# TensorE passes four stage boundaries without a barrier and waits for the modulated rows' low parts instead

## The diff under test

TensorE's part of `even_in`, `mlp` and `fox_in` no longer waits for the end of the stage before on the other engines. In the first tile of these stages it waits instead, ahead of f = 0, for the low parts of all four token tiles, of the last one only f = 0 to 3, and ahead of f = 4 for the other half of the last tile. To this end ScalarE and VectorE make the last token tile in two halves: four scale-and-shift instructions, a high copy and a low subtraction of 128x512 each, twice. The other engines keep their barriers.

```diff
@@ -1708,21 +1708,36 @@
     mm.then_inc(*k.T.step("turned", s, t))
 
 
+def spread_parts(t):
+    return ((0, DK),) if t < XT - 1 else ((0, DK // 2), (DK // 2, DK))
+
+
 def spread_scalar(k, act, s, t, ut):
 
     act.wait_ge(*k.after("turned", s, t))
     act.wait_ge(*k.after("spread gains", s))
-    for f in range(DK):
-        act.activation(ut[:, t, f, :], k.PS[:, 4 * (f // 4) + t, (f % 4) * P:(f % 4 + 1) * P], ACT.Identity,
-                       scale=k.GPC[:, f:f + 1], bias=k.BPC[:, f:f + 1]).then_inc(*k.A.step())
-    act.wait_ge(*k.A.now())
-    act.activation(k.XH[:, :, t * P:(t + 1) * P], ut[:, t, :, :], ACT.Copy).then_inc(*k.A.step("u hi", s, t))
+    for a, b in spread_parts(t):
+        for f in range(a, b):
+            act.activation(ut[:, t, f, :], k.PS[:, 4 * (f // 4) + t, (f % 4) * P:(f % 4 + 1) * P], ACT.Identity,
+                           scale=k.GPC[:, f:f + 1], bias=k.BPC[:, f:f + 1]).then_inc(*k.A.step())
+        act.wait_ge(*k.A.now())
+        act.activation(k.XH[:, a:b, t * P:(t + 1) * P], ut[:, t, a:b, :], ACT.Copy).then_inc(*k.A.step("u hi", s, t, a))
 
 
 def spread_vector(k, dve, s, t, ut):
-    dve.wait_ge(*k.after("u hi", s, t))
     cols = slice(t * P, (t + 1) * P)
-    low(k, dve, k.XL[:, :, cols], ut[:, t, :, :], k.XH[:, :, cols], "u lo", s, t)
+    for a, b in spread_parts(t):
+        dve.wait_ge(*k.after("u hi", s, t, a))
+        low(k, dve, k.XL[:, a:b, cols], ut[:, t, a:b, :], k.XH[:, a:b, cols], "u lo", s, t, a)
+
+
+def unit_columns(k, pe, s, f):
+
+    if f == 0:
+        for t in range(XT):
+            pe.wait_ge(*k.after("u lo", s, t, 0))
+    elif f == DK // 2:
+        pe.wait_ge(*k.after("u lo", s, XT - 1, f))
 
 
 def finish_rows(k, dve, s):
@@ -1938,6 +1953,8 @@
         wh, wl = chunk_pair(k, pe, n)
         bank_free(name)
         for f in range(DK):
+            if name == "x0":
+                unit_columns(k, pe, 0, f)
             w = slice((int(name[1]) % 2 * DK + f) * P, (int(name[1]) % 2 * DK + f + 1) * P)
             mm = products(pe, k.PS[:, ring_bank(name), :], wh[:, w], wl[:, w], k.XH[:, f, 0:SEQ], k.XL[:, f, 0:SEQ], f == 0, f == DK - 1)
         mm.then_inc(*T.step("ev", name))
@@ -2473,6 +2490,8 @@
             if r >= 3:
                 pe.wait_ge(*k.after("relu", s, r - 3))
             for f in range(DK):
+                if r == 0:
+                    unit_columns(k, pe, s, f)
                 w = slice(((m % 2) * DK + f) * P, ((m % 2) * DK + f + 1) * P)
                 mm = products(pe, k.PS[:, r % 3, :], wh[:, w], wl[:, w], k.XH[:, f, 0:SEQ], k.XL[:, f, 0:SEQ], f == 0, f == DK - 1)
             mm.then_inc(*k.T.step("mlp1", s, r))
@@ -2645,6 +2664,8 @@
         if m >= 4:
             pe.wait_ge(*k.after("fox qk", m - 4))
         for f in range(DK):
+            if m == 0:
+                unit_columns(k, pe, 2, f)
             w = slice(((m % 2) * DK + f) * P, ((m % 2) * DK + f + 1) * P)
             mm = products(pe, k.PS[:, m % 4, :], wh[:, w], wl[:, w], k.XH[:, f, 0:SEQ], k.XL[:, f, 0:SEQ], f == 0, f == DK - 1)
         mm.then_inc(*k.T.step("fox", m))
@@ -3108,6 +3129,9 @@
           "even_in": even_in_gpsimd}
 
 
+UNBARRED = [("tensor", "even_in"), ("tensor", "mlp"), ("tensor", "fox_in")]
+
+
 def stage_list():
 
     return ([("pool",), ("route", 0, XT + 1), ("moe", 0), ("latent",), ("attend",), ("attout",),
@@ -3270,7 +3294,7 @@
             if f is None:
                 prog.mark("end", n, kind)
                 continue
-            if n and st[0] not in ("route", "latent", "enter"):
+            if n and st[0] not in ("route", "latent", "enter") and (kind, st[0]) not in UNBARRED:
                 for other in ("scalar", "vector", "tensor", "gpsimd"):
                     if other != kind:
                         eng.wait_ge(*k.after("end", n - 1, other))
```

## What the kernel has to compute

```python
for layer in range(DEPTH):                                   # DEPTH = 2
    shift, scale, gate = ada_mod(c, ada_w[layer, 0], ada_b[layer, 0])
    u = x * (1.0 + scale) + shift                            # modulated rows
    y = even_mixer(u, ...) if layer == 0 else fox_attention(u, ...)   # both begin with u @ w_in
    x = layer_norm(ALPHA * x + gate * y, ...)
    shift, scale, gate = ada_mod(c, ada_w[layer, 1], ada_b[layer, 1])
    u = x * (1.0 + scale) + shift                            # modulated rows
    y = jnp.square(jax.nn.relu(u @ w1 + b1)) @ w2 + b2
    x = layer_norm(ALPHA * x + gate * y, ...)
```

## Baseline

| what | value |
|---|---|
| time, median of three | 2850.92 us (2836.63 to 2851.04) |
| profiled execution, time / span | 2852.62 us / 2850.9 us |
| PE, DVE, ACT busy | 2549.3, 1859.7, 1359.4 us (89%, 65%, 48%) |
| chain that ended last, by engine | PE 75%, DVE 15%, ACT 5%, issue 3% |

### Its profile

How to read it: one execution, slowest core, us unless ns; L and a number is a source line. 1 busy time by engine, 2 the same in 40 slices (tenths; PEclk the granted TensorE clock), 3 DMA queues, 4 the chain that set the end, 5 groups by cost and what they waited for, 6 DMA issues and landing times.

```text
span 2850.9 us, 31032 instructions
## 1 busy us (share of the span) xinstructions
PE 2549.3 (89%) x11490; PEld 2026.4 (71%) x11490; DVE 1859.7 (65%) x2228; ACT 1359.4 (48%) x1898; POOL 213.2 (7%) x221
## 2 busy tenths in 40 slices
PE   5879999899996999988987888989897988899997
PEld 2758888687775888865765677877666667688886
DVE  4679999754627999976945656546783663644346
ACT  2258888644624888865422412213332663323321
POOL 1022222100002222210000000000000000000000
PEclk9789999899997999998987899999998898899999
DMA  7279993432016999334211345432211003222230
GB/s 253 106 287 368 365 366 109 157 130 74 1 62 236 368 366 365 141 133 171 74 45 45 104 169 182 172 120 102 75 60 44 1 1 118 68 103 103 76 109 30
DMA packets 100149, 417.53 MB, mean 146 GB/s; under 512 B 25752, under 2 KB 26112, under 8 KB 60560
## 3 DMA queue, kind: packets, MB, share of 16 engines
q1 hardware_dynamic: 70976, 373.27, 36.0%
q0 software_dynamic: 29024, 42.28, 4.2%
HBM read 483.87 MB, written 48.76 MB: 187 GB/s over the span
## 4 chain that ended last, share of the span: by engine, by line
PE 75%; DVE 15%; ACT 5%; issue 3%; DMA 1%; SPq 0%; DVEq 0%; POOL 0%; ACTq 0%; POOLq 0%
PE psum L107 22%; PE psum L108 21%; PE psum L109 21%; PE psum L763 3%; DVE w_low L276 2%; PE psum L1590 1%; ACT w_high L254 1%; DVE ada_sum L1622 1%; PE psum L507 1%; DVE rg_in L2239 1%; DMA raw<-in_ada 1%; PE psum L378 1%; DVE gla_head L2239 1%; PE psum L780 1%; DVE residual_tmp L1840 1%
## 5 line engine op out<-in xcount | busy, mean ns | idle before, releaser
L276 DVE TENSOR_TENSOR w_low<-raw,w_high 128x2048 fp32r<-128x2048 f32 (+1 forms) x212 | 477.6, 2262 | 272.4 <-ACT w_high L254 251.4
L254 ACT ACTIVATE w_high<-raw 128x2048 fp32r<-128x2048 f32 (+1 forms) x212 | 399.4, 1890 | 328.6 <-PE psum L109 315.1
L107 PE MATMUL psum<-x_high,w_high 128*128 128x512 f32 x848 | 349.3, 412 | 40.2 <-DVE w_low L276 25.9
L108 PE MATMUL psum<-x_high,w_low 128*128 128x512 f32 x848 | 340.3, 401 | 0.0
L109 PE MATMUL psum<-x_low,w_high 128*128 128x512 f32 x848 | 338.3, 399 | 0.0
L107 PE MATMUL psum<-w_high,mlp_high 128*128 128x512 f32 x512 | 204.3, 399 | 27.6 <-DVE mlp_low L953 11.5
L107 PEld LDWEIGHTS psum<-x_high,w_high 128*128 128x128 f32 x848 | 161.2, 190 | 87.8 <-issue 40.3
L108 PE MATMUL psum<-w_high,mlp_low 128*128 128x512 f32 x512 | 202.4, 395 | 0.0
L109 PE MATMUL psum<-w_low,mlp_high 128*128 128x512 f32 x512 | 202.2, 395 | 0.0
L107 PE MATMUL psum<-w_high,xg_high 128*128 128x512 f32 x480 | 195.3, 407 | 6.2 <-DVE xg_low L874 6.2
L108 PEld LDWEIGHTS psum<-x_high,w_low 128*128 128x128 f32 x848 | 161.1, 190 | 43.7 <-issue 5.8
(11 more groups left out here) (541 smaller groups left out, 5380.0 us busy)
## 6 DMA issues: line engine op xcount, KB each, us to landing
raw<-in_moe SPq DMA_DIRECT2D x138, 1024.0 KB
raw_extra<-in_moe SPq DMA_DIRECT2D x102, 1024.0 KB
raw<-in_mlp SPq DMA_DIRECT2D x64, 1024.0 KB
raw<-in_ada SPq DMA_DIRECT2D x48, 1024.0 KB
raw<-in_evin SPq DMA_DIRECT2D x10, 1024.0 KB
rows<-in_rows POOLq DMA_DIRECT2D x18, 512.0 KB, 4.8
raw<-in_foxqk SPq DMA_DIRECT2D x8, 1024.0 KB
xn_rows<-xn_tiles POOLq DMA_DIRECT2D x9, 512.0 KB, 3.0
```

Source lines behind the costliest of these rows:

```text
L107: pe.matmul(out, ah, bh, start=first, stop=False)
L108: pe.matmul(out, al, bh, start=False, stop=False)
L254: act.activation(wh[:, 0:w], raw[:, 0:w], ACT.Copy).then_inc(*k.A.step("high", c))
L276: dve.tensor_tensor(wl[:, 0:w], k.RAW[k.RAW_AT[c]][:, 0:w], wh[:, 0:w].bitcast(F32), ALU.subtract).then_inc(*k.V.step("low", c))
```

## Expected

PE was taken to bound the kernel nearly everywhere, but to stand idle at four boundaries, the chain running through ACT and DVE. 3 x 5.5 + 2.1 = 18.6 us saved gave 2833 us, range 2822 to 2842.

## On the chip

The edit saved 0.69% of the run time.

| | before | after |
|---|---|---|
| median of ten runs each, us | 2846.45 (2836.63 to 2851.26) | 2829.56 (2816.93 to 2832.11) |
| profiled execution, time / span, us | 2852.62 / 2850.9 | 2831.91 / 2830.1 |
| PE / DVE / ACT busy, us | 2549.3 / 1859.7 / 1359.4 | 2546.2 / 1860.1 / 1359.7 |

The ratio is 0.9931 with a 95% interval of 0.9913 to 0.9949: about 0.7% faster, or 19.6 us of 2846.45 (14.5 to 24.8).

The account below looks back on a forecast made before the run.

Parts of the forecast that it names:

- The wait was for the split of a weight chunk that the first tile does not need yet: First mlp: only the barrier makes PE wait for a chunk split, 1.89 us on ACT and 2.29 us on DVE.
- Making the last tile in two halves brings the rest: First product needs four of eight scale-and-shift instructions (1.45 us), half a high copy (0.55) and half a low part (0.65).
- 5.5 us at a boundary: First mlp, fox_in and second mlp: PE starts 5.5 us earlier at each, at the first mlp near 1585.1.
- The 2.1 us at even_in: DVE is held by a 2.3 us split to about 1310.6; the half low part ends near 1311.3 against 1313.45.
- PE does not stop for the second half: Second half follows about 2 us later, while the first twelve products take over 2.7 us even at full clock.
- The later stages keep the head start: Behind the boundary PE is busy without a gap for 40 to 118 us in three later stages, so the stage moves.
- The row finishing of VectorE at the start of mlp: It stays where it was, but PE needs its results only at the sixth tile, some 6 us later.
- longer as the prediction feared: A little may be lost in the first mlp and even_in, where DVE takes turns on the chain; no size given.
- The slow clock of the first 4.9 us moves along and neither costs nor gives: Behind the boundaries, the 4.9 us of slow clock shift with the earlier start, with no gain or loss.

## Looking back

### Why the prediction was right

The main cause is the earlier first product of PE (TensorE) at the four boundaries, where the stages even_in, mlp (twice) and fox_in begin. From the start of the last token tile's scale and shift to the first product it took 8.25 us at both mlp stages and at fox_in, and takes 3.02; at even_in 5.23, and takes 3.13. That makes 3 x 5.23 + 2.1 = 17.8 us, of 20.8 between the two profiled spans and of 19.6 by the ratio of all runs (0.9931, 0.9913 to 0.9949).

- **The wait was for the split of a weight chunk that the first tile does not need yet.** Right. With the barriers taken off but the last tile whole, the distance was 5.38 us at these three boundaries; with all barriers kept and only the chunk split moved over the boundary, to the start of the next stage, it was 5.33. So about 2.9 us at each, 8.6 us in all, come from no longer waiting for that split, and nothing from the barrier as such. For the whole time these two kernels say less: their ratios to the kernel before were 0.9986 (0.9966 to 1.0006) and 0.9977 (0.9956 to 0.9999).
- **Making the last tile in two halves brings the rest.** Right: from 5.38 to 3.02 us at three boundaries and from 5.23 to 3.13 at even_in, 9.2 us in all. At the three boundaries the halves do so only because PE waits for each by itself: with the halves made but the barriers kept, the distance was 8.49 us, longer than before (at even_in 4.94 us, 0.29 shorter), and the time did not change (0.9994, 0.9975 to 1.0013). The prediction put the first product, behind a half low part and its hand-overs, 2.75 us after the tile's start, and 3.02 were measured; the half high copy took 0.63 us instead of 0.55. So 5.5 us at a boundary turned out 5.23. The 2.1 us at even_in were measured as 2.1, and there the half low part started as soon as VectorE was through with a chunk split, as the prediction had it. The Trainium skill, "Perfetto Trace Analysis", section "Optimizing Scalar/DVE Operations", says that breaking up instructions may let work finish sooner where these engines are not saturated but leave bubbles on another. The trace agrees (ScalarE 48% and VectorE 65% busy before), with the condition that the run with the barriers kept shows: the waiting engine must wait for the part.
- **PE does not stop for the second half.** Right: at the first mlp its low part ended 1.9 us after the first product, and the thirteenth product, the first to need it, started 4.3 us after; at the 0.23 us from start to start that the products take at the full clock, the twelve ahead of it would still fill 2.7 us.
- **The later stages keep the head start.** Right on the whole: the stretches between the boundaries changed by 2.04 us or less, in both directions. The row finishing of VectorE at the start of mlp absorbed nothing there: PE was busy for the whole of the first 30 us, and its first wait after that was 3.24 us instead of 3.03. The first mlp was 2.04 us shorter, not longer as the prediction feared.
- **The slow clock of the first 4.9 us moves along and neither costs nor gives.** This step missed, by little. At the first mlp the products left the 1.2 GHz level (granted 0.50) 3.1 us after the first one instead of 4.9; ahead of the first one PE had stood idle for 3.98 us instead of 8.34. From the first product to the same later one it took 29.5 us instead of 30.4 at the first mlp, 12.7 instead of 13.4 at fox_in, 30.2 instead of 30.8 at the second mlp, 19.1 instead of 19.6 at even_in: 2.7 us together. Whether this belongs to the change stays open: with the halves made and the barriers kept, where PE stood idle longer than before (9.45 us at the first mlp), the same stretch of the first mlp took 29.9 us and that of the second 30.7.

The predicted sum of 18.6 us was thus close partly because two small errors, 0.8 us too much at the boundaries and 2.7 us too little behind them, have opposite signs. That the time of 2829.56 us lies so near the 2833 forecast is in part luck: the forecast was reckoned from 2850.92, the median of three executions of the kernel before, and ten gave 2846.45.

### What to carry to other kernels

A stage barrier costs what the other engines do last in their old stage, so look at what that is: prefetch work for the next stage placed behind the last thing that the waiting engine needs was worth 2.9 us at each boundary here, and moving it over the boundary freed as much as taking the barrier away. Cutting the last tile in parts pays only where the consumer waits for each part; otherwise the added instruction can be on the path (0.23 us at three boundaries here, while the fourth gained 0.29). Where one kernel's executions spread by more than the change is worth, read the gain as a distance at each place: 3.02 against 8.25 us was the same to a few hundredths at three boundaries, while the ratio of the kernel with half the gain (barriers off, last tile whole) could not be told from 1.

### What the runs showed of the hardware

A wait of PE of the same length can leave the clock at its high or at its low level (2.4 or 1.2 GHz). In the first mlp PE waits for VectorE for 3.03 us at one place, for the low part of a hidden tile (`mlp_low`); the PE timelines of three kernels, first the halves with the barriers kept, then the kernel before, then the barriers off with the whole tile:

```profile
1635.38 0.47 PE L107 MATMUL psum<-w_high,mlp_high 128*128 128x512 f32 x1 [3.03 <-DVE mlp_low L953]
1635.69 0.39 PE L108 MATMUL psum<-w_high,mlp_low 128*128 128x512 f32 x1
```

```profile
1654.22 0.76 PE L107 MATMUL psum<-w_high,mlp_high 128*128 128x512 f32 x1 [3.03 <-DVE mlp_low L953]
1654.78 0.63 PE L108 MATMUL psum<-w_high,mlp_low 128*128 128x512 f32 x1
```

```profile
1638.23 0.77 PE L107 MATMUL psum<-w_high,mlp_high 128*128 128x512 f32 x1 [3.03 <-DVE mlp_low L953]
1638.79 0.63 PE L108 MATMUL psum<-w_high,mlp_low 128*128 128x512 f32 x1
```

After one and the same wait, a product takes 0.39 us in one execution and 0.63 in the two others, and over the 40 us stretch that holds the wait the granted clock was 1.00, 0.96 and 0.91. No slow product follows the wait in the first of these, six do in the second and fourteen in the third. In the change none follows, after a wait of 3.24 us, and with the splits moved six do, after 3.04. The Trainium skill, "TensorE: Matmul & The Clock Gate", Part 1, says that the number of slow products at a kernel's start varies between runs of one kernel and should not be fitted to. These traces fit that, though they show it in mid-kernel and with one execution of each kernel.

From its first product to the next last tile the first mlp took 413.6 (the change), 414.4 (halves, barriers kept), 415.7 (before), 418.5 (barriers off, whole tile) and 418.5 us (splits moved). The missing share of the clock, times the length of the stretch and summed over twelve stretches of that stage, comes to about 15, 15, 17, 21 and 21 us in the same order; in the stretch from 70 to 90 us behind the first product the granted clock was 0.83 in the first three and 0.75 in the two last. So the length of this stage went with its clock. With one profile of each, this study does not show whether the lower clock is chance or comes with those two edits.

The fox stage shows the same. Stretches of the kernel before, then after, with the same 607 products (busy us and count of PE, PEld, DVE, ACT, POOL, then the granted clock, the share of DMA and GB/s):

```profile
2210.50:2344.70 134.20, 125.11 (x607) 91.86 (x607) 91.78 (x252) 82.55 (x264) 0.00 (x0) 0.91 0.00 1
```

```profile
2192.80:2331.50 138.70, 130.18 (x607) 95.89 (x607) 91.79 (x251) 82.55 (x264) 0.00 (x0) 0.87 0.00 1
```

4.5 us more at a granted clock of 0.87 instead of 0.91, of which later stretches gave back a part: a stage that the change does not touch moves by about as much as the change gains at one boundary. Ahead of even_in, where all five kernels run the same instructions, the last tile began at 1308.3, 1307.0, 1294.8, 1291.4 and 1306.3 us (before, the change, barriers off, halves with barriers, splits moved). These 17 us are about as much as the times of any one of the kernels spread (14 to 21 us); most of them arise in the first 200 us, where the granted clock was 0.88 and 0.91 in the two early executions and 0.83 in the three others, so that PE had made as many products by 190 and 187 us as the kernel before by 200. From the last tile ahead of even_in to the end of the span, which leaves that part out, the five took 1542.6, 1523.1, 1536.7, 1540.1 and 1533.9 us: the change is 19.5 us shorter than the kernel before, and the two kernels with 8.6 and 8.8 us from the boundaries (barriers off, splits moved) are 5.9 and 8.7 us shorter.
